# Seven modulation chunks summed by VectorE among the projection loads; gathers, modulation columns and ranks in products of 32 stationary columns

## The diff under test

Of the 16 later modulation chunks (m = 0 to 15), m = 0 to 6 are loaded among the last projection chunks. VectorE multiplies each with its factor per partition and adds it into `added_rows`; one set of four products with ones (`added_sum`) sums that over the partitions into the bank where chunk 7 then adds. The buffers of those chunks are given back with the second halves of projections 8 and 11, which wait for VectorE's sums. The other nine chunks stand in slots 24 to 26. The heads of the last unit and the first modulation columns move into the first output projection. `in_columns` splits a product of 128 stationary columns into four of 32, each into its own 32 partitions; it is used for the modulation columns, a fold of router parts, the ranks, and the gathers of the first two jobs. The bias product of the first job moves ahead of the last four chunks of its first matrix. The load of `h_tok` waits for `added_sum`, as `added_rows` lies in its place. Changes that only carry these on (semaphore names, indices) are left out below.

```diff
-ADA_B_PER_SLOT = N_ADA_B // WIN_TAIL
+ADA_ADDED_AT = (13, 13, 13, 17, 19, 19, 21)
+ADDED = len(ADA_ADDED_AT)
+FIRST_LOADS = ([("win", i) for i in range(8)] + [("ada", m) for m in range(3)] + [("win", i) for i in (8, 9, 10)]
+               + [("ada", m) for m in range(3, ADDED)] + [("win", 11)] + [("ada", m) for m in range(ADDED, N_ADA_B)])
+ADDED_BEFORE = {8: (3, 3), 11: (ADDED, ADDED - 3)}
+
+
+def win_at(i):
+    return C_WIN + FIRST_LOADS.index(("win", i))
+
+
+def ada_at(m):
+    return C_WIN + FIRST_LOADS.index(("ada", m))
+
+
+ADA_AT = {WIN_SLOTS: (7, 8), WIN_SLOTS + 1: range(9, 12), WIN_SLOTS + 2: range(12, 16)}
...
 
+        added_rows = region(0, 2048)
         ADA_HOME = [bank[2][:, 0:16], bank[3][:, 0:16]]
         PAIR_ROWS, PAIR_COLUMNS = (bank[7], bank[3]), (bank[2][:, 0:4], bank[5][:, 384:388])
 
...
@@ -547,12 +563,12 @@
                     sp.dma_start(ring[(first + j) % RING][:, :], w[order[j]].rearrange("p k n -> p (k n)")) \
                       .then_inc(landed[(first + j) % RING], 16)
 
-            def ada_chunks(first, sets):
-                for n in range(KT * len(sets)):
-                    slot_free(first + n)
-                    k, at = n % KT, CHUNK * sets[n // KT]
-                    sp.dma_start(ring[(first + n) % RING][:, :], w_ada[0][k * P:(k + 1) * P, at:at + CHUNK]) \
-                      .then_inc(landed[(first + n) % RING], 16)
+            def ada_chunk(m):
+                n = ada_at(m)
+                slot_free(n)
+                k, at = m % KT, CHUNK * (1 + m // KT)
+                sp.dma_start(ring[n % RING][:, :], w_ada[0][k * P:(k + 1) * P, at:at + CHUNK]) \
+                  .then_inc(landed[n % RING], 16)
 
...
-            block_chunks(C_WIN, w_in, range(1, N_WIN), WIN_ORDER)
-            ada_chunks(C_ADA_B, (1, 2))
+            for kind, i in FIRST_LOADS[1:]:
+                if kind == "win":
+                    block_chunks(win_at(i) - i, w_in, (i,), WIN_ORDER)
+                else:
+                    ada_chunk(i)
...
 
-            pool.wait_ge(S.mix_saved, DIFF_HEADS)
+            pool.wait_ge(S.ada_summed, 1)
             pool.dma_start(h_tok, x[0].rearrange("(a p) d -> p a d", p=P)).then_inc(S.tok_loaded, 16)
...
+            def in_columns(home, lhs, rhs, start=True, stop=True):
+
+                for g in range(lhs.shape[1] // 32):
+                    mm = nc.tensor.matmul(home[32 * g:32 * g + 32, :], lhs[:, 32 * g:32 * g + 32], rhs, start=start, stop=stop,
+                                          skip_group_check=True)
+                return mm
...
-            def ada(n):
-
-                home, at = (bank[7], bank[3])[n // KT - 1], C_ADA_B - N_ADA_A
-                arrived(at + n)
-                w = ring[(at + n) % RING]
-                if n == 2 * KT:
-                    pe.wait_ge(S.neg_max, UNITS)
-                k = n % KT
+            def added_sum():
+
+                pe.wait_ge(S.ada_added, ADDED)
+                for g in range(4):
+                    mm = nc.tensor.matmul(bank[7][32 * g:32 * g + 32, :], ones[:, 0:32], added_rows[:, 512 * g:512 * g + 512],
+                                          start=True, stop=False)
+                mm.then_inc(S.ada_summed, 1)
+
+            def ada(m):
+
+                home = (bank[7], bank[1])[m // KT]
+                arrived(ada_at(m))
+                w = ring[ada_at(m) % RING]
+                if m == KT:
+                    pe.wait_ge(S.proj_saved, N_WIN)
+                k = m % KT
                 for g in range(4):
                     mm = nc.tensor.matmul(home[32 * g:32 * g + 32, :], silu_c[:, k, :], w[:, 512 * g:512 * g + 512],
-                                          start=(k == 0), stop=(k == KT - 1))
+                                          start=(m == KT), stop=(k == KT - 1))
                 mm.then_inc(S.chunk_done, 1)
 
...
                 for h in range(4):
-                    mm = nc.tensor.matmul(PAIR_COLUMNS[i % 2][:, h:h + 1], ada_rows[i % 2][:, h * P:(h + 1) * P], group_sum,
-                                          start=True, stop=True)
+                    mm = in_columns(PAIR_COLUMNS[i % 2][:, h:h + 1], ada_rows[i % 2][:, h * P:(h + 1) * P], group_sum)
                 mm.then_inc(S.ada_turned, 1)
 
             def ada_columns(n):
 
                 pe.wait_ge(S.ada_saved, ADA_PAIRS + n + 1)
                 for h in range(4):
-                    mm = nc.tensor.matmul(ADA_HOME[n][:, 4 * h:4 * h + 4], ada_rows[n + 1][:, h * P:(h + 1) * P],
-                                          ident[:, 0:P:32], start=True, stop=True)
+                    mm = in_columns(ADA_HOME[n][:, 4 * h:4 * h + 4], ada_rows[n + 1][:, h * P:(h + 1) * P], ident[:, 0:P:32])
                 mm.then_inc(S.ada_turned, 1)
 
...
                 if half == 0:
                     arrived(n)
                     if i >= 2:
                         pe.wait_ge(S.proj_saved, i - 1)
                 w, home = cols(n), bank[i % 2][:, half * T:(half + 1) * T]
+                added, count = ADDED_BEFORE.get(i, (0, 0))
+                if half == 1 and count:
+                    pe.wait_ge(S.ada_added, added)
                 for k in range(KT):
                     lhs, rhs = w[:, k, half * P:(half + 1) * P], hT[:, k * T:(k + 1) * T]
                     if c in (4, 5, 10, 11):
                         lhs, rhs = hT[:, k * T + half * P:k * T + (half + 1) * P], w[:, k, :]
                     mm = nc.tensor.matmul(home, lhs, rhs, start=(k == 0), stop=(k == KT - 1))
                 if half == 1:
-                    mm.then_inc(S.chunk_done, 1)
+                    mm.then_inc(S.chunk_done, 1 + count)
...
@@ -907,12 +942,13 @@
             for slot in range(4, WIN_SLOTS + WIN_TAIL):
                 if slot < WIN_SLOTS:
                     win_half(slot // 2, slot % 2)
-                else:
-                    for n in range(ADA_B_PER_SLOT):
-                        ada(N_ADA_A + ADA_B_PER_SLOT * (slot - WIN_SLOTS) + n)
+                if slot == WIN_SLOTS:
+                    added_sum()
+                for m in ADA_AT.get(slot, ()):
+                    ada(m)
                 if slot in TURN_AT:
                     turn_attention(TURN_AT.index(slot))
-                if slot in HEADS_AT:
+                if slot in HEADS_AT[:-1]:
                     heads(HEADS_AT.index(slot))
                 if slot in UNIT_AT:
                     scores(UNIT_AT.index(slot))
@@ -920,13 +956,15 @@
                     pe.wait_ge(S.sub_sq, 1)
                     pe.wait_ge(S.neg_max, sum(at < SUB_AT for at in UNIT_AT))
                     ones_over(sq, 2, 2, S.sub_ssq)
-            ada_columns(0)
 
             def out_first():
                 arrived(C_WOUT)
                 w = cols(C_WOUT)
                 pe.wait_ge(S.mix_ready, 1)
                 for n, some in enumerate((range(KT - 1), (KT - 1,))):
+                    if n == 1:
+                        heads(UNITS - 1)
+                        ada_columns(0)
                     pe.wait_ge(S.mix_saved, UNITS - 1 + n)
                     for h in range(2):
                         for k in some:
...
                     for a in range(TT):
-                        mm = nc.tensor.matmul(bank[7][:, E_N * (a + 1):E_N * (a + 2)], x_parts[:, a * P:(a + 1) * P], fold,
-                                              start=True, stop=True)
+                        mm = in_columns(bank[7][:, E_N * (a + 1):E_N * (a + 2)], x_parts[:, a * P:(a + 1) * P], fold)
...
             pe.wait_ge(S.masks_ready, 1)
-            nc.tensor.matmul(bank[1][:, 0:2 * E_N], before, routed, start=True, stop=False, skip_group_check=True)
-            nc.tensor.matmul(bank[1][:, E_N:3 * E_N], ones, routed[:, 0:1, :].broadcast_to([P, 2, E_N]), start=False, stop=False,
-                             skip_group_check=True)
-            nc.tensor.matmul(bank[1][:, 2 * E_N:3 * E_N], ones, routed[:, 1, :], start=False, stop=True,
-                             skip_group_check=True).then_inc(S.ranks_ready, 1)
+            in_columns(bank[1][:, 0:2 * E_N], before, routed, stop=False)
+            in_columns(bank[1][:, E_N:3 * E_N], ones, routed[:, 0:1, :].broadcast_to([P, 2, E_N]), start=False, stop=False)
+            in_columns(bank[1][:, 2 * E_N:3 * E_N], ones, routed[:, 1, :], start=False).then_inc(S.ranks_ready, 1)
...
@@ -1088,8 +1123,8 @@
             def gather_one(n, blocks, home):
                 for k in blocks:
                     for a in range(TT):
-                        mm = nc.tensor.matmul(home(k), h_tok[:, a, k * P:(k + 1) * P], pick[:, a, SLOTS * n:SLOTS * (n + 1)],
-                                              start=(a == 0), stop=(a == TT - 1))
+                        mm = in_columns(home(k), h_tok[:, a, k * P:(k + 1) * P], pick[:, a, SLOTS * n:SLOTS * (n + 1)],
+                                        start=(a == 0), stop=(a == TT - 1))
                 return mm
...
                 mm.then_inc(S.gates_turned, 1)
```

(41 more changed lines are left out.)

## The computation

```
mod = silu(c) @ w_ada + b_ada                # c: 1 x 1024, w_ada: 1024 x 6144
sh1, sc1, gt1, sh2, sc2, gt2 = split(mod, 6)
h = rms_norm(x, g) * (1 + sc1) + sh1         # x: 256 x 1024
proj = h @ w_in                              # 1024 x 3072: q, k, v of two attentions
mix = concat(diff_attention, neighbourhood_attention) @ w_out
x = x + gt1 * rms_norm(mix, g_post_mix)
h2 = rms_norm(x, g) * (1 + sc2) + sh2
logits = h2 @ w_router                       # 32 experts, top 4 of each token
# every expert: w1[e] is 1024 x 2048, w2[e] is 1024 x 1024, clamped SwiGLU between
x = x + gt2 * rms_norm(moe(h2), g_post_ffn)
# then a second model of two layers, whose code the change leaves alone
```

## Where the time went without the edit

| quantity | value |
|---|---|
| median of 3 runs | 1932.94 us (1928.41 to 1933.81) |
| the profiled execution's own time | 1929.34 us |
| its span in the profile | 1927.0 us |
| granted clock of TensorE | 0.999 of full speed |
| TensorE products busy | 1863.3 us (97%) |
| VectorE busy | 666.4 us (35%) |
| ScalarE busy | 370.6 us (19%) |
| moved by DMA | 564.53 MB, mean 293 GB/s |
| chain that ended last | TensorE 77%, DMA 15% |
| slots 4 to 27 | 45.4 to 155.3 us of the span |
| output projection, router | 156.3 to 200.7 us |
| first expert job's first gather | 200.76 us |

### Its profile

One profiled execution on the slowest core, in us unless ns is written; L12 is line 12 of the kernel. 1 busy time (PEld: TensorE's weight loads), 2 busy tenths in 40 slices (PEclk: granted clock), 3 DMA queues, 4 the chain that ended last, 5 costly groups with the idle time before them and its releaser, 6 DMA issues.

```text
span 1927.0 us, 26967 instructions
## 1 busy us (share of the span) xinstructions
PE 1863.3 (97%) x10407; PEld 1112.9 (58%) x10408; DVE 666.4 (35%) x1289; ACT 370.6 (19%) x836; POOL 35.4 (2%) x57
## 2 busy tenths in 40 slices
PE   8999999999999999999989999999999999999998
PEld 6877444333334344443333336878888478888864
DVE  2451411011111111110111104255565559755564
ACT  2231311011111111110101103342211031321111
POOL 2200000000000000000000001000000000000000
PEclk9999999999999999999999999999999999999999
DMA  9959799999989979999999999434455543355430
GB/s 367 284 214 414 281 419 421 422 421 422 422 352 386 422 309 420 422 422 421 422 421 421 422 421 334 140 92 127 153 175 175 175 153 111 110 169 161 162 110 22
DMA packets 156547, 564.53 MB, mean 293 GB/s; under 512 B 10814, under 2 KB 94040, under 8 KB 101952
## 3 DMA queue, kind: packets, MB, share of 16 engines
q1 hardware_dynamic: 153312, 554.96, 74.3%
q0 software_dynamic: 2416, 7.87, 1.3%
q10 hardware_dynamic: 752, 0.75, 0.1%
HBM read 562.49 MB, written 1.05 MB: 292 GB/s over the span
## 4 chain that ended last, share of the span: by engine, by line
PE 77%; DMA 15%; SPq 4%; DVE 2%; issue 1%; ACT 0%; ACTq 0%; DVEq 0%
PE psum L1038 15%; DMA ring<-in_w_dram 14%; PE psum L1422 12%; PE psum L1066 9%; PE psum L1514 6%; PE psum L1214 5%; SPq L581 4%; PE psum L793 3%; PE psum L1566 3%; PE psum L860 3%; PE psum L1008 2%; PE psum L1025 2%; PE psum L1450 2%; PE psum L1636 2%; PE psum L1047 1%; DMA ring<-in_ada_blocks_dram 1%
## 5 line engine op out<-in xcount | busy, mean ns | idle before, releaser
L1038 PE MATMUL psum<-ring,arena 128*64 128x512 f32 x2176 | 491.7, 596 | 39.7 <-DMA ring<-in_w_dram 39.7
L1038 PEld LDWEIGHTS psum<-ring,arena 128*64 128x64 f32 x2176 | 151.5, 137 | 371.2 <-issue 250.1
L2506 DVE TENSOR_SCALAR arena<-psum 128x512 f32<-128x512 f32 x34 | 23.5, 692 | 725.1 <-PE psum L1047 725.1
L1066 PE MATMUL psum<-ring,arena 128*64 128x512 f32 x1088 | 241.0, 595 | 3.3
L1066 PEld LDWEIGHTS psum<-ring,arena 128*64 128x64 f32 x1088 | 77.6, 137 | 144.9 <-issue 144.9
L1866 ACT ACTIVATE arena<-arena 128x512 f32<-128x512 f32 x34 | 21.4, 630 | 559.8 <-DVE arena L2506 559.8
L1422 PE MATMUL psum<-arena,mixT 128*128 128x256 f32 x528 | 120.9, 379 | 0.0
L1422 PEld LDWEIGHTS psum<-arena,mixT 128*128 128x128 f32 x528 | 98.8, 190 | 12.6
L1422 PE MATMUL psum<-ring,hT 128*128 128x256 f32 x352 | 83.5, 379 | 0.0
L1008 PE MATMUL psum<-arena 128*128 128x128 f32 x544 | 75.1, 281 | 0.0
L1008 PEld LDWEIGHTS psum<-arena 128*128 128x128 f32 x544 | 65.9, 191 | 11.7 <-issue 11.7
(11 more groups left out here) (521 smaller groups left out, 2212.2 us busy)
## 6 DMA issues: line engine op xcount, KB each, us to landing
ring<-in_w_dram SPq DMA_DIRECT2D x384, 1024.0 KB, 23.3
ring<-in_ffn_w_dram SPq DMA_DIRECT2D x66, 1024.0 KB, 5.4
ring<-in_w_ada_dram SPq DMA_DIRECT2D x16, 1024.0 KB, 10.8
ring<-in_odd_w_in_dram SPq DMA_DIRECT2D x16, 1024.0 KB, 5.6
ring<-in_even_w_in_dram SPq DMA_DIRECT2D x13, 1024.0 KB, 12.6
ring<-in_w_in_dram SPq DMA_DIRECT2D x12, 1024.0 KB, 38.7
ring<-in_ada_blocks_dram SPq DMA_DIRECT2D x8, 1024.0 KB, 17.0
ring<-in_w_out_dram SPq DMA_DIRECT2D x4, 1024.0 KB, 14.5
```

Source lines behind the costliest of these rows:

```text
L1038: mm = nc.tensor.matmul(bank[4 + q][64 * h:64 * h + 64, :], xg[:, k, SLOTS * r:SLOTS * (r + 1)], ring[(C_MOE + k) % RING][:, (2 * h + q) * ...
L1066: mm = nc.tensor.matmul(bank[7][64 * h:64 * h + 64, :], act_T[:, at:at + 64], w[:, k, 512 * h:512 * h + 512], start=(f == 0), stop=(f == 7))
```

## Timing with the edit

Faster: a run takes 0.54% less time than it did.

| | before | after |
|---|---|---|
| median of 6 runs each | 1931.16 us (1927.88 to 1936.30) | 1920.51 us (1918.92 to 1922.34) |
| ratio after to before | | 0.9946, 95% interval 0.9935 to 0.9957 |
| the profiled execution's own time | 1929.34 us | 1922.34 us |
| its span | 1927.0 us | 1920.0 us |

A forecast was written before the change was run, and what follows sets the result against it. TensorE was taken as the limit up to the expert phase; 4.4 us net from the modulation chunks and 1.5 us from narrow products made 5.9 us, giving 1927.0 us, range 1922.5 to 1930.8 us.

The forecast's parts named there:

- What bounds the kernel there: Up to the first expert job: TensorE's products stand back to back from 84 to 190 us; its gains shift the rest.
- The modulation chunks: TensorE ahead of the expert phase: seven chunks leave, one closing set comes, 5.4 us less; net 4.4 us after a wait.
- new wait for the last attention unit: At the last attention unit: TensorE arrives near 147.9 us, VectorE's chain doesn't move, about 1 us of wait.
- VectorE's room: While TensorE projects: VectorE has gaps for about 7 x 2.4 us more, and the loads come early enough.
- The narrow products: Gathers, columns and ranks as products of 32 stationary columns: 1.5 us gained, with zero quite possible.
- The bias product: First expert job: the bias product only changes place, with no gain or loss counted.
- The strongest way to the other side: Projections 8 and 11 wait for late sums, narrow products cost issue four times: 7 us or more back, 1935 us; slower 0.05.

## Afterwards

### Why the prediction was right in its path and wrong in its size

The main cause of the measured gain is less TensorE time between the start of the kernel and the first expert job: 7.8 us at the start of that job's second matrix (227.10 us before, 219.31 and 219.36 us after in two traces), and 8.0 us of the whole time between executions of equal clock (1928.42 and 1920.43 us). About half comes from the modulation chunks that moved to VectorE (4.2 us with that part of the change alone), half from the narrow products (3.8 us with them alone).

**What bounds the kernel there.** The prediction said that TensorE is the limit up to the first expert job and that every gain ahead shifts all the rest. Right: in a second trace of the changed kernel, 7.7 us ahead of 34 jobs stayed 7.6 us at the last job (1156.43 us against 1164.06 us) and 7.6 us in the span (1919.4 against 1927.0 us). In its first trace the lead grew to 9.3 us at the last job, and a stretch at 1.2 GHz behind it brought it down to 7.0 us.

**The modulation chunks.** The prediction counted 5.4 us less on TensorE, 1 us of new wait for the last attention unit, 4.4 us net. Right, and near in size: nine chunks take 8.5 us where sixteen took 14.6 us and the closing set 1.1 us, so 5.0 us less; the new wait was 0.73 us; and with this part alone the second matrix of the first job came 4.20 us earlier (222.90 against 227.10 us; median 1924.71 us against 1931.61 us).

**VectorE's room.** The prediction gave the seven sums 7 x 2.4 us and said that they fit. Right: six took 2.35 us each and the first, a product with one tensor operand, 1.28 us. The last ended 1 us before the next attention unit's scores were there, and TensorE had no idle time in the projections whose second halves wait for the sums (45.00 of 45 us busy from 90 to 135 us):

```profile
128.49 2.35 DVE L2394 SCALAR_TENSOR_TENSOR arena<-ring,small,arena 128x2048 f32<-128x2048 f32 x1
131.83 1.29 DVE L2353 SCALAR_TENSOR_TENSOR arena<-psum,arena 128x512 f32<-128x512 f32 x2 [0.99 <-PE psum L840]
```

This is the timeline of VectorE after: the last sum, then the idle time before the next unit's shift. The Trainium skill ("VectorE: DVE Perf Modes", section "The perf-mode tier table (the rule you actually need)") gives, for 2048 elements of float32 in SBUF, 1227 ns for `tensor_scalar` and 2293 ns for `tensor_tensor`. The 1278 ns of the `tensor_scalar` here and the 2349 ns of `scalar_tensor_tensor`, which also reads two tensors, lie within 5% of that.

**The narrow products: the step that failed.** The prediction put 1.5 us on them, "with zero quite possible". They gave 3.8 us when they alone were put into the kernel before, and 3.6 us were lost when all were made wide in the changed one. The term was mis-sized in two places.

First, the price. Four narrow instructions in place of one wide one take 0.069 us in place of 0.122 us with 64 columns streaming; the estimate allowed 0.07 to 0.12 us and went to the middle, where the row of 256 streaming columns (0.26 us for four), scaled down to 64, already gives 0.066 us. With the gathers alone put back to wide products, 2.3 us of the path were lost.

Second, the modulation columns, where one or four columns stream, were hardly weighed. 32 wide instructions with one column took 3.9 us, 128 narrow ones 1.7 us (0.12 against 0.053 us for the same work); 16 with four columns took 2.0 us, 64 narrow ones 0.9 us. Of these 3.3 us about 1.6 us reached the path, as TensorE then waited for an early load (1.24 us in one trace) that it had met without a wait before. The ranks gave nothing: their 0.26 us went into a wait for VectorE.

The rows of weight loads show what became cheaper. One set of modulation columns, the kernel before and then the kernel after:

```profile
28.51 1.04 PEld L745 LDWEIGHTS psum<-small,arena 128*128 128x128 f32 x8
...
28.96 0.35 PEld L708 LDWEIGHTS psum<-small,arena 128*32 128x32 f32 x32 [0.33 <-ACT arena L1813]
```

Eight loads of 128 columns fill 1.04 us, 32 loads of 32 columns 0.35 us, though one such load lasts 112 ns on average: loads into different column groups overlap. The Trainium skill ("TensorE: Matmul & The Clock Gate", section "LDWEIGHTS (loading the stationary operand)") says that a weight load's time goes by its columns, P / 1.2 ns. An estimate from that figure: four loads of 32 columns cost as much as one of 128, 0.107 us, if they follow each other. The 0.053 us for four products here is half of it, so in this trace they don't. The Trainium skill ("TensorEngine Tiling (Array Packing)", section "Key Properties") says that different tiles can load weights and multiply in parallel, and that agrees with the rows.

**Why the time fell outside the range.** The step that failed accounts for about a third of the miss. The forecast of 1927.0 us was 1932.94 us, the median of three runs (1928.41 to 1933.81 us), less 5.9 us; the measured time was 6.5 us lower. Of that, 1.8 us lie in the starting point, as six runs of the kernel before had a median of 1931.16 us. About 2 us are the path's (7.8 us in place of 5.9 us, nearly all from the narrow products). The remaining 2.8 us are what the medians moved beyond the path. With 3.8 us for the narrow products and all else as it was, the same sum gives 1924.7 us, inside the stated range of 1922.5 to 1930.8 us; the measured time lies another 4.2 us lower, by the starting point and by what the medians moved beyond the path.

**The bias product.** The prediction said that it only changes place. On the path this held, as with the bias product put back behind the first matrix the second matrix came 0.13 us later, beyond what early loads had already shifted. Its effect on the time wasn't settled (1922.96 us with it put back, 1920.51 us without, overlapping intervals).

**The strongest way to the other side**, late sums of VectorE and the narrow products' issue paid four times over, to 1935 us, didn't come up: the projections didn't wait for the sums, and four times the instructions took less time in every group.

**What the sum had no term for: the clock.** The median moved by 10.65 us and the path by 7.8 us. Executions of the kernel before differ by up to 9 us, and that goes with the mean granted clock: 1928.42 us at 0.999 and 1934.15 us at 0.996. One trace of it ran at 1.2 GHz for part of 222 to 232 us, in the first expert job (its second matrix started at 230.94 us in place of 227.10 us), and again near 1215 us. Of the changed kernel's 11 executions 9 had 0.999, of 41 of the kernel before 16. That goes with about 2.0 us of the 10.0 us between the means. None of the six traces of the changed kernel and its variants shows the early stretch; four of them have a wait of 0.7 to 0.8 us for VectorE's activation near the place where it began, but the two with wide gathers lack that wait and kept the clock too. Whether the change itself makes such stretches rarer, or the runs happened to fall so, stays open: of the four kernels with a part of the change undone, 12 of 21 executions had 0.999.

### What to carry to other kernels

Where a float32 product with 128 stationary columns streams 64 columns or fewer and TensorE sets the pace, price it by its weight loads, not by its streaming, and try it as four products of 32 columns into their own partitions: here that took more than half off at one and four columns and 44% at 64. Then subtract the waits that it exposes: of the 3.4 us that the gathers saved, 2.3 us reached the path, and of the columns' 3.3 us about 1.6 us. When work moves to an idle engine, follow the next chain that this engine feeds; here it gave back 0.7 us of 5.0 us. Start a forecast of under 0.5% from more than three runs. And where executions of one kernel spread by more than the effect, compare those of equal granted clock, and the starts of one landmark in the traces, before a difference of medians is explained by the change.

### What the hardware showed beyond that

- In load-bound jobs the lead over before isn't the path's: it went from 7.79 us at the first job to 9.40 us at the ninth in one trace of the changed kernel, and from 7.74 to 7.32 us in the other, with TensorE's work in between the same. Between two executions of one kernel, then, the same job started 2.1 us apart (442.27 and 444.35 us); the reason wasn't tested.
- The granted clock can fall to 1.2 GHz while TensorE is busy without a gap: 7.00 of 7 us busy before 222 us in the second trace before, 10.00 of 10 us before 1200 us in the first trace after. From the last job's second matrix to the end it took 762.9 and 763.0 us in the two traces without a stretch near 1205 to 1215 us, 765.2 to 765.5 us in the five whose granted clock averaged 0.93 over 1190 to 1240 us, and 763.9 us in the one with 0.97. So such a stretch costs about 2.3 us. What sets it off wasn't tested.
